# Weights stored in the order of their loads, and pairs of units divided along the contraction

## What was changed

The host now writes the weights in the order in which they are loaded: each unit is one array of 128 partitions, and each partition's part is one run (16 KB for a unit of the second layer, 8 KB or 4 KB for one of the first). The bytes loaded are the same. The pairs of an own product are divided otherwise: the first unit holds the first half of the contraction for all 1024 columns of the product, the second the other half. The product waits for the second unit only at its middle, and a new semaphore (`pair_read`) lets the first unit's place be filled again from that point. The number of matmuls and their shapes stay the same.

```diff
+IN_PAIRS = (U_Q0, U_Q1, U_Q2, U_K2, U_Z, U_V2)
...
+def first_of_pair(u):
+    return u - u % 4 in IN_PAIRS and u % 2 == 0
...
+PAIR_PRODUCTS = [n for n in G_USES.names if n in ("q0p0", "q0p1", "k2p0", "k2p1", "zp0", "zp1", "v2p0", "v2p1")
+                 or n in [q for q, _ in QUERIES]]
...
+def by_rows(w):
+    return w.reshape(-1, P, w.shape[1]).transpose(1, 0, 2)
+def packed_a(w_in, w_out):
+    w, o = by_rows(w_in), by_rows(w_out)
+    units = []
+    for h in range(GH):
+        units += [w[:, KHALF * u:KHALF * (u + 1), c + h * DV:c + (h + 1) * DV] for c in (VCOL, ZCOL) for u in range(2)]
+        units += [o[:, 4 * h + 2 * u:4 * h + 2 * u + 2] for u in range(2)]
+    return [u.reshape(P, UE) for u in units]
+A_V, A_Z, A_OUT = 0, 2, 4
+def packed_qk(w_in):
+    w = by_rows(w_in)
+    return [w[:, :, (h + i * GH) * P:(h + i * GH + 1) * P].reshape(P, KC * P) for h in range(GH) for i in range(2)]
+def packed_b(b_w_in, wk0, w_kv, b_w_out):
+    import numpy as np
+    w_b, w_s, o_b, wk_e = by_rows(b_w_in), by_rows(w_kv), by_rows(b_w_out), by_rows(wk0)
+    units = []
+    for u in range(UNITS):
+        s, i = u - u % 4, u % 4
+        if s in IN_PAIRS:
+            w = w_s if s in (U_K2, U_V2) else w_b
+            col = DI * {U_Q0: 0, U_Q1: 1, U_Q2: 2, U_Z: GROUPS, U_K2: 2, U_V2: GROUPS + 2}[s] + 512 * (i // 2)
+            k = slice(KHALF * (i % 2), KHALF * (i % 2 + 1))
+            unit = np.concatenate([w[:, k, col:col + 512], w[:, k, col + DI // 2:col + DI // 2 + 512]], 2)
+        elif s == U_WK:
+            unit = wk_e[:, :, 256 * i:256 * (i + 1)]
+        elif s == U_OUT:
+            h = (0, HH, 4, HH + 4)[i]
+            unit = o_b[:, h:h + 4, :]
+        elif s == U_V0:
+            col = DI * GROUPS + 512 * (i // 2) + (DI // 2) * (i % 2)
+            unit = w_s[:, :, col:col + 512]
+        else:
+            col = DI * {U_K1: 1, U_V1: GROUPS + 1}[s] + 512 * i
+            unit = w_s[:, :, col:col + 512]
+        units.append(unit.reshape(P, 2 * UE))
+    return units
...
-        def half_unit(col, u):
-            return (w_a[:, KHALF * u:KHALF * (u + 1), col:col + DV], KHALF, DV, G_A + KHALF * u)
+        def half_unit(h, kind, u):
+            return (w_first[6 * h + kind + u], KHALF, DV, G_A + KHALF * u)
         def qk_a(h, i):
-            return (w_a[:, :, h * P + i * GH * P:h * P + i * GH * P + P], KC, P, G_A)
+            return (w_qk[2 * h + i], KC, P, G_A)
         def out_unit(h, u):
-            return (o_a[:, 4 * h + 2 * u:4 * h + 2 * u + 2, :], 2, DM, G_OUT + 2 * u)
+            return (w_first[6 * h + A_OUT + u], 2, DM, G_OUT + 2 * u)
         def v_a(h, u):
-            return half_unit(VCOL + h * DV, u)
+            return half_unit(h, A_V, u)
         def head_units(h, last):
-            units = [v_a(h, 0), v_a(h, 1), half_unit(ZCOL + h * DV, 0), half_unit(ZCOL + h * DV, 1)]
+            units = [v_a(h, 0), v_a(h, 1), half_unit(h, A_Z, 0), half_unit(h, A_Z, 1)]
             units += [out_unit(h - 1, 1)] if last else [qk_a(h + 1, 0), qk_a(h + 1, 1)]
             return units + [out_unit(h, 0)] + ([] if h == GH - 2 else [out_unit(h, 1)])
...
-        def big_unit(u):
-            s, i = u - u % 4, u % 4
-            pair_col = 512 * (i // 2) + (DI // 2) * (i % 2)
-            if s in (U_Q0, U_Q1, U_Q2, U_Z):
-                col = DI * {U_Q0: 0, U_Q1: 1, U_Q2: 2, U_Z: GROUPS}[s] + pair_col
-                return w_b[:, :, col:col + 512]
-            if s == U_WK:
-                return wk_e[:, :, 256 * i:256 * (i + 1)]
-            if s == U_OUT:
-                h = (0, HH, 4, HH + 4)[i]
-                return o_b[:, h:h + 4, :]
-            col = DI * {U_K1: 1, U_K2: 2, U_V0: GROUPS, U_V1: GROUPS + 1, U_V2: GROUPS + 2}[s]
-            col += 512 * i if s in (U_K1, U_V1) else pair_col
-            return w_s[:, :, col:col + 512]
         def low_view(u):
             return ring_lo[PLACE[u]].rearrange("p (k c) -> p k c", k=KC)
...
         def slot_view(u):
-            k = HEADS if u // 4 == U_WK // 4 else 4 if u >= U_OUT else KC
+            k = HEADS if u // 4 == U_WK // 4 else 4 if u >= U_OUT or u - u % 4 in IN_PAIRS else KC
             return ring[PLACE[u]].rearrange("p (k c) -> p k c", k=k)
...
-                sp.dma_start(unit_view(raw[slot], unit), unit[0]).then_inc(raw_full[slot], 16)
+                sp.dma_start(raw[slot][:, 0:unit[1] * unit[2]], unit[0]).then_inc(raw_full[slot], 16)
...
-                    sp.dma_start(raw_lr[:, :, :], w_a[:, :, LRCOL:LRCOL + RANK]).then_inc(lr_in, 16)
+                    sp.dma_start(raw_lr[:, :, :], w_lr).then_inc(lr_in, 16)
...
                 if units_before(u):
-                    sp.wait_ge(g_full, G_USES.nth(LAST_READER[units_before(u)[-1]]))
-                sp.dma_start(slot_view(u), big_unit(u)).then_inc(w_in[PLACE[u]], 16)
+                    w = units_before(u)[-1]
+                    if first_of_pair(w):
+                        sp.wait_ge(pair_read, PAIR_PRODUCTS.index(LAST_READER[w]) + 1)
+                    else:
+                        sp.wait_ge(g_full, G_USES.nth(LAST_READER[w]))
+                sp.dma_start(ring[PLACE[u]], w_second[u]).then_inc(w_in[PLACE[u]], 16)
...
             def own_product(name, u, lhs, beside=None):
-                o, w = g_bank(name), [landed(u), landed(u + 1)]
+                o = g_bank(name)
                 for k in range(KC):
+                    if k % KHALF == 0:
+                        w = landed(u + k // KHALF)
                     for half in range(2):
-                        ins = nc.tensor.matmul(o[half_rows(half), :], lhs[:, k, 0:OWN], w[half][:, k, :], start=k == 0, stop=k == KC - 1)
+                        ins = nc.tensor.matmul(o[half_rows(half), :], lhs[:, k, 0:OWN],
+                                               w[:, k % KHALF, 512 * half:512 * (half + 1)], start=k == 0, stop=k == KC - 1)
+                    if k == KHALF - 1:
+                        ins.then_inc(pair_read, 1)
                     if beside:
                         beside(k)
                 ins.then_inc(g_full, 1)
...
-        x=x[0], a_w_in=a_w_in[0], w_gate_up=np.concatenate([a_w_gate_up[0], a_b_gate[0:1]], 0), a_w_out=a_w_out[0],
-        wk0=np.asarray(w_kv)[:, 0:DI].T, w_kv=w_kv, b_w_in=b_w_in[0], b_w_out=b_w_out[0],
+        x=x[0], w_lr=by_rows(np.asarray(a_w_in[0])[:, LRCOL:LRCOL + RANK]),
+        w_gate_up=np.concatenate([a_w_gate_up[0], a_b_gate[0:1]], 0),
+        w_qk=np.stack(packed_qk(np.asarray(a_w_in[0]))),
+        w_first=np.stack(packed_a(np.asarray(a_w_in[0]), np.asarray(a_w_out[0]))),
+        w_second=np.stack(packed_b(np.asarray(b_w_in[0]), np.asarray(w_kv)[:, 0:DI].T, np.asarray(w_kv), np.asarray(b_w_out[0]))),
```

More of the change, by code:

```diff
@@ L232, in staged, with trunk @@
     return n % 2, STAGED[n - 2][1:] if n >= 2 else None
-def trunk(nc, x, a_w_in, w_gate_up, a_w_out, wk0, w_kv, b_w_in, b_w_out, gains, final_norm, consts, core_consts, out):
+def by_rows(w):
[35 more added lines that the diff above has]
+    return units
+def trunk(nc, x, w_lr, w_gate_up, w_qk, w_first, w_second, gains, final_norm, consts, core_consts, out):
     ctx = ExitStack()
@@ L384, in trunk @@
         t_full, t_fa, t_fd = sem("t_full"), sem("t_fa"), sem("t_fd")
+        pair_read = sem("pair_read")
         w_in = [sem(f"w_in{i}") for i in range(PLACES)]
```

## The program it belongs to

```python
def gla_mixer(h, w_in, w_gate_up, b_gate, g_out, w_out):
    proj = h @ w_in                       # 1024 -> 5136: q, k, v, z, lr
    ...
    return o.astype(h.dtype) @ w_out      # 2048 -> 1024
...
kv = (rmsnorm(x, kv_norm) @ w_kv)         # 1024 -> 12288: K and V of three groups
...
def dilated_mixer(h, w_in, k_shared, v_shared, w_out):
    proj = h @ w_in                       # 1024 -> 8192: three queries and a gate
    ...
    o = jnp.sum(wts[..., None] * jnp.stack(outs, axis=0), axis=0)
    o = o.reshape(B, S, D_INNER) * jax.nn.silu(z.astype(jnp.float32))
    return o.astype(h.dtype) @ w_out      # 2048 -> 1024
```

## Where the time went without the edit

| | before |
|---|---|
| time, median of 3 runs | 744.78 us (738.38 to 749.09) |
| span of the profiled execution, slowest core | 746.6 us |
| spans of its 8 cores | 720.7 to 746.6 us |
| TensorE matmul busy | 688.1 us (92%) |
| VectorE, ScalarE, GpSimd busy | 357.5, 261.3, 45.9 us |
| HBM read by this core | 125.70 MB |
| chain that ended last | TensorE 77%, DMA 19% |

### Its profile

How to read it: one execution, slowest core, us unless ns; L and a number is a source line. 1 busy time by engine, 2 the same in 40 slices (tenths; PEclk the granted TensorE clock), 3 DMA queues, 4 the chain that set the end, 5 groups by cost and what they waited for, 6 DMA issues and landing times.

```text
span 746.6 us, 9021 instructions; the slowest of 8 cores (720.7 to 746.6 us)
## 1 busy us (share of the span) xinstructions
PE 688.1 (92%) x3586; PEld 499.6 (67%) x3586; DVE 357.5 (48%) x817; ACT 261.3 (35%) x486; POOL 45.9 (6%) x62
## 2 busy tenths in 40 slices
PE   4899999999999999999999489995959999999785
PEld 3688888888888888888886245552417736569561
DVE  3777277672776737855685221221125348522001
ACT  5555353253532535442424223332134424322000
POOL 0041001310013100320000000000000000000000
PEclk9999999999999999999999889998858878888989
DMA  7331143311333113331399989999998999855592
GB/s 212 114 111 31 28 145 130 112 29 30 119 107 113 30 28 119 108 113 57 79 215 250 273 242 279 232 272 275 277 314 235 283 283 309 288 161 183 153 341 98
DMA packets 69372, 126.54 MB, mean 170 GB/s; under 512 B 2609, under 2 KB 19121, under 8 KB 69330
## 3 DMA queue, kind: packets, MB, share of 16 engines
q1 hardware_dynamic: 69330, 125.97, 56.3%
HBM read 125.70 MB, written 0.26 MB: 169 GB/s over the span
## 4 chain that ended last, share of the span: by engine, by line
PE 77%; DMA 19%; ACT 1%; DVE 1%; issue 1%; SPq 0%; ACTq 0%; DVEq 0%
PE PJ L1359 44%; PE PJ L1588 9%; PE AT L1359 8%; DMA arena<-in_b_w_in 8%; DMA wstore<-in_w_kv 5%; DMA arena_f<-in_b_w_in 4%; PE AT L1472 3%; PE PJ L1596 2%; DMA arena<-in_b_w_out 2%; PE PJ L1649 2%; PE PJ L1807 1%; PE AT L1495 1%; DMA x<-in_x 1%; PE AT L1416 1%; PE PJ L1657 1%
## 5 line engine op out<-in xcount | busy, mean ns | idle before, releaser
L1359 PE MATMUL PJ<-wstore_r,hT_hi 128*128 128x512 f32 x512 | 159.9, 393 | 0.0
L1359 PEld LDWEIGHTS PJ<-wstore_r,hT_hi 128*128 128x128 f32 x512 | 94.6, 188 | 19.0
L567 ACT ACTIVATE wstore_r<-wstore,gain 128x128 fp32r<-128x128 f32 (+2 forms) x144 | 78.0, 618 | 68.6 <-PE PJ L1359 68.6
L1359 PE MATMUL PJ<-wstore_r,hT_lo 128*128 128x512 f32 x256 | 99.9, 390 | 0.0
L1359 PE MATMUL PJ<-wstore_r,arena_r 128*128 128x512 f32 x400 | 97.2, 397 | 0.0
L878 DVE SCALAR_TENSOR_TENSOR wstore_r<-wstore,gain,wstore_r 128x128 fp32r<-128x128 f32 (+2 forms) x144 | 87.8, 669 | 16.4 <-ACT wstore_r L567 16.3
L1588 PE MATMUL PJ<-arena,arena_f 128*64 128x512 f32 x208 | 87.0, 678 | 4.4 <-DMA wstore<-in_w_kv 4.4
L1588 PE MATMUL PJ<-wstore,arena_f 128*64 128x512 f32 x144 | 79.2, 705 | 10.1 <-DMA arena<-in_b_w_in 10.1
L1359 PEld LDWEIGHTS PJ<-wstore_r,arena_r 128*128 128x128 f32 x400 | 75.7, 190 | 17.6 <-DVE x L967 0.2
L1359 PEld LDWEIGHTS PJ<-wstore_r,hT_lo 128*128 128x128 f32 x256 | 48.0, 188 | 10.3
L967 DVE TENSOR_TENSOR x<-PJ,x 128x512 f32<-128x512 f32 x64 | 42.8, 687 | 23.6 <-PE PJ L1359 23.3
(11 more groups left out here) (232 smaller groups left out, 996.3 us busy)
## 6 DMA issues: line engine op xcount, KB each, us to landing
arena<-in_w_kv SPq DMA_DIRECT2D x11, 2048.0 KB, 22.4
wstore<-in_w_kv SPq DMA_DIRECT2D x9, 2048.0 KB, 25.3
wstore<-in_a_w_in SPq DMA_DIRECT2D x16, 1024.0 KB, 6.4
arena<-in_b_w_in SPq DMA_DIRECT2D x8, 2048.0 KB, 28.6
wstore<-in_b_w_in SPq DMA_DIRECT2D x6, 2048.0 KB, 25.2
wstore<-in_a_w_out SPq DMA_DIRECT2D x8, 1024.0 KB, 6.0
arena<-in_b_w_out SPq DMA_DIRECT2D x3, 2048.0 KB, 21.7
wstore<-in_a_w_in SPq DMA_DIRECT2D x8, 512.0 KB, 4.6
```

The source lines that it names most:

```text
L567: ins = nc.scalar.activation(dst[:, j, :], src[:, j, :], ACT.Copy, scale=gain[:, unit[3] + j:unit[3] + j + 1])
L1359: ins = nc.tensor.matmul(out_ap, stat_[a], mov[b], start=start and i == 0, stop=stop and i == 2)
```

## Timing with the edit

New time over old: 0.9244, so faster.

The kernel after takes 686.96 us (685.36 to 689.18), the kernel before on the same chip 744.05 us (738.38 to 749.09). The ratio is 0.9244 with a 95% interval of 0.9182 to 0.9306: 57 us less. The spans of the eight cores of after lie between 679.7 and 685.2 us, where those of before spread from 720.7 to 746.6 us. The slowest core of that profiled execution of before (core 0) and its neighbour (core 1) were granted 0.81 of the full clock in nearly all stretches of 10 us from 560 to 680 us.

A forecast was written before the change was run, and what follows sets the result against it. The second layer's weight stream was taken as the limit until about 606 us. About 20 us from its rate, 1 at the end, 2 to 4 from the division and 3 from the clock made about 28 us: 717 us, range 694 to 737.

The forecast's parts named there:

- main term: Second-layer weight stream, 404.1 to 606.4 us: longer runs raise its rate by 10%, about 20 us less over 202 us.
- clock term: Fewer pauses of TensorE raise its granted clock of 0.88 to 0.91 a little, some 3 us less.
- The end of the kernel: The exposed 11.5 us transfer at the end gets shorter with the faster stream, 1 us less.
- The division: Own products start on their first unit and release it half a product earlier: 2 to 4 us less at landing waits.
- The bound: TensorE, already busy 84% and more of these stretches, becomes the limit, so no more than about 50 us gained.
- The other side: Long runs use the 16 DMA engines worse: 5% off the shared rate costs 10 us; slower by over 2%, chance 0.05.

## Afterwards

### Why the prediction was wrong

The direction and the mechanism were right: the weight stream of the second layer was the limit, longer runs made it faster, the first layer gained nothing (its products end at 404.1 us before and 406.1 us after), and TensorE became the limit afterwards. The forecast was 717 us (694 to 737), about 28 us less than before; the kernel took 687 us, 57 us less. The step that failed is the size of the main term, "I take 10% of the rate": the rate rose by 26%. The clock term, 3 us, was too small as well.

**Main cause.** The second layer's weights come in runs of 16 KB per partition instead of 2 KB and 1 KB (4 KB for the output weights), and the stream rises from 268 to 337 GB/s (430 to 600 us, slowest cores), 26% and not 10%. Over all eight cores it is 267 to 279 against 337 to 340. With the stored order alone, the pairs divided as before, the kernel took 689.3 us, 6.7% less than before, at 334 GB/s. With the runs cut to 2 KB and all else as after it took 704.6 us at 311 GB/s. With 16 KB runs strewn 704 KB apart it took 684.7 and 685.4 us at 343 GB/s. So it is mainly the length of the runs; that a unit lies in one piece isn't needed once they are long. With 2 KB runs it counts for something: while the DMA engines were busy, strewn 2 KB runs moved 310 GB/s (mean of the eight cores, pairs divided as after, key units in long runs), 2 KB runs in one piece 319 and 16 KB runs 338. The Trainium skill, "HBM Reference", Specifications (TRN2), gives about 358 GB/s as a core's share when both cores of a pair stream. The 337 to 343 GB/s with all eight cores streaming agree with a ceiling close above the rate that was reached.

**The rate stood in the trace of before and was discounted.** The end of the kernel before, with output units in 4 KB runs among the loads, moved 301 GB/s at a DMA share of 0.89, 338 per full share. That is what the kernel after reaches (337 GB/s at 1.00 from 430 to 600 us). The stretches from 405 to 480 and 480 to 540 us, which the forecast scaled, had 275 and 290 per full share, and 338 is 23% and 17% more. By taking 10% the prediction put about half of that distance down to other cores having finished. No run had 4 KB runs throughout, so what the two did at that end stays open.

The prediction also scaled only the speed of busy engines. The share itself rose from 0.92 and 0.94 to 1.00 in the two stretches read. That fits the ring, where a unit that is read sooner frees its place sooner, while before late units delayed the next loads; no run tested this by itself. For 405 to 480 us that is 21% from faster engines (332 against 275 GB/s per full share) times 9% from the fuller queue (1.00 against 0.92), together the 31% from 253 to 332 GB/s.

The prediction's main term was 10% of the 202 us from the end of the first layer to the last late landing. With the measured rate it reads 202 us x (1 - 268/337) = 41 us instead of 20, and the sum 49 us instead of 28, which gives 696 us. Even this holds only as long as the stream sets the pace: after the change TensorE was idle for 0.9 us of the 135 us from 405 to 540 us, so a still faster stream would have brought next to nothing there. The end of the kernel, for which 1 us was forecast, became 2 us shorter on the slowest cores: from the start of the second product of group 2's values it took 57.0 us before and 54.9 us after.

**The clock term was mis-sized too.** Some 3 us were expected from a higher clock. Between the second gate product and the first product of group 2's values TensorE worked without a pause in both kernels. The slowest core before took 52.7 us for it at a granted clock of 0.79, core 4 of the same execution 46.3 us at 0.94, and the slowest core after 43.4 us at 1.00. So this part alone gave 9 us on the slowest cores, of which 6 us belong to a level of 0.81 that only two of the eight cores before had for long, and 3 us to the rest. Roughly how much of the 57 us that level is can be read from other executions: eight of the kernel before, in later comparisons, in which no core's mean clock was under 0.95 took 736.3 to 743.6 us (median 739.0). That is 52 us more than the kernel after, so the level is worth about 5 us. The clock lost in and just behind the pauses brought nothing of its own: with 18 filler matmuls ahead of three landing waits of the kernel before, the clock from 405 to 430 us, with the first of these waits, was 1.00 instead of 0.84 to 0.94, and the time stayed (737.0 us against 739.0 us, ratio 0.9961, interval 0.9905 to 1.0016). The Trainium skill, "TensorE: Matmul & The Clock Gate", tells in Part 1 of a current limit that holds the clock of a whole die at 13/16 when several of its cores run dense matmuls. The records here have 0.81 in fully busy windows of cores 0 and 1, which agrees in size; that the other two cores of their die did not stay at that level does not agree, and no run shows what set it off.

**The division.** Starting a product on its first unit and releasing that unit earlier was given 2 to 4 us (the sum of 28 us takes the 4). With it alone, on the matrices as before, the kernel took 718.0 us, 2.9% less than before and far more than said, and the DMA engines were busier (share 0.97 against 0.92, 289 against 268 GB/s). On top of the stored order it brought 2.3 us, from 689.3 to 687.0 us, but the ratios' intervals overlap (0.9288 to 0.9376 and 0.9182 to 0.9306), so this isn't clear of zero. That the last figure is of the size forecast is luck: the working did not see that the stored order would take the same waits away.

**The bound.** "No more than about 50 us", from TensorE becoming the limit, was too low by 7 us. It was read from a busy share in which the matmuls ran at 0.88 to 0.91 of the clock, and took that busy time as fixed. From 405 us to the end of the span the slowest core's busy time fell by 27 us (294.8 to 267.7 us) with the same matmuls, beside 34 us less idle time (341.6 - 294.8 = 46.8 us before, 280.2 - 267.7 = 12.5 us after). Cores 2 to 7 of before had 274 to 281 us busy there, so half and more of the 27 us is the slowest core's lower clock.

**The other side.** The fear that long runs, each bound to one partition, would use the 16 DMA engines worse has no support: the share is 1.00 at 337 GB/s in one piece, and 0.99 at 343 GB/s strewn.

### What to carry to other kernels

When several cores stream weights at once and the profile shows the DMA engines above 90% busy but well below the rate that they reach elsewhere in the same trace, look at the length of the contiguous run per partition first: here 2 KB runs (with some of 1 KB) gave 268 to 311 GB/s on the slowest cores and 16 KB runs 334 to 343. How long is long enough was not tried: no kernel had 4 or 8 KB runs throughout. Scale such a stream by both the speed of busy engines and the share in which they are busy, as in a ring of places late units delay the next ones. Ask also where the next limit lies, and at which clock its busy time was measured. Changes that remove the same wait don't add: 6.7% and 2.9% alone made 7.6%.

### What the runs showed of the hardware

- Runs of 2 KB are not long enough for the full rate with eight cores streaming. Per full share of the DMA engines the eight cores moved on average 293 GB/s with strewn 2 KB and some 1 KB runs, 310 with strewn 2 KB runs and the pairs divided as after, 319 with 2 KB runs in one piece, and 338 and 345 with 16 KB runs. The Trainium skill, "DMA: Bandwidth & Descriptors", Specifications, names 512 B as the least transfer for line rate. The measurements differ: against the 338, 2 KB runs were 6% short in one piece and 8% strewn, or 13% with 1 KB runs among them.
- With long runs all cores became nearly equal: spans within 5.5 us of each other, before within 25.9 us.
- Between 1.00 and half, the granted clock has a level of 0.81 that can last over 100 us on a fully busy TensorE. It came to neighbouring cores together: cores 0 and 1 in the profiled execution of before, cores 2 to 5 in that of the kernel with fillers, while the others stood at 0.91 to 1.00. In the executions without a trace, too, the mean clock was low in both cores of such a pair or in neither, as 0.955 and 0.952 on cores 4 and 5 with the 16 KB runs strewn, where the other six had 0.990 to 0.996. What selects the pair stays open.
